# Input projection and mLSTM of a hybrid decoder layer: one program in place of two

## What was changed

`stage1` and `stage2` become one program, `stage12`. The eight token tiles get a buffer each and are loaded at once, interleaved with the first weights; the order of kinds is now mv, gates, qk, mo, q, k, v; there is one set of weights, loaded and split in quarters; a ring of four PSUM banks takes the products instead of six. The qk products stay on chip, in the tile that the convolution reads. The eight chunk steps are cut into seven pieces each, and every engine does one piece per half group of the 32 late products (mo, q, k, v), from the fifth half group on. The softmax attention and all later programs are as they were.

```diff
+    r1w = Region(A_W, 48 * KB)
+    WH1 = r1w.take("WH1", [P, KT, CH], f32r)
+    WL1 = r1w.take("WL1", [P, KT, CH], f32r)
+    RW = r1w.take("RW", [P, KT, CH])
-    xin = r1.take("xin", [P, 2, D])
-    xn = r1.take("xn", [P, 2, D])
+    xin = Region(A_W + 48 * KB, 32 * KB).take("xin", [P, TT, D])
...
-    KINDS = ("q", "k", "v", "mv", "qk", "mo")
+    KINDS = ("mv", "qk", "mo", "q", "k", "v")
+    LATE = [(n, j) for n in range(2, len(KINDS)) for j in range(TT)]
+    NL = len(LATE)
+    OUTS = [("mv", j) for j in range(TT)] + [("g", 0), ("g", 1)] + [("qk", j) for j in range(TT)] + [(KINDS[n], j) for n, j in LATE]
-    RING = 6
+    RING = 4
+    STEP0, SLOTS_A_STEP = 4, 7
+    def slot(h):
+        p = h - STEP0
+        return (p // SLOTS_A_STEP, p % SLOTS_A_STEP) if p >= 0 else (None, p)
+    AFTER = range(2 * NL, STEP0 + (TT + 1) * SLOTS_A_STEP)
...
             def _(sp):
+                def weights(n):
+                    for q in range(4):
+                        sp.dma_start(RW[:, 2 * q:2 * q + 2], w_in[:, 2 * q:2 * q + 2, COLS[n]:COLS[n] + CH]).then_inc(s_raw[q], 16)
...
+                sp.dma_start(xin[:, 0], x2[tok(0), :]).then_inc(s_x[0], 16)
                 sp.dma_start(wb1[:], A["attn_norm_w"][0].partition_broadcast(P)).then_inc(s_wb, 16)
+                for t in range(1, TT):
+                    sp.dma_start(xin[:, t], x2[tok(t), :]).then_inc(s_x[t], 16)
+                    if t <= 4:
+                        q = t - 1
+                        sp.dma_start(RW[:, 2 * q:2 * q + 2], w_in[:, 2 * q:2 * q + 2, COLS[0]:COLS[0] + CH]).then_inc(s_raw[q], 16)
...
             def _(act):
+                def split_hi(n, q):
+                    act.wait_ge(s_raw[q], 16 * (n + 1))
+                    if n >= 1:
+                        if q < 3:
+                            act.wait_ge(s_wused, 3 * (n - 1) + q + 1)
+                        else:
+                            act.wait_ge(s_out, OUT_OF[KINDS[n - 1], TT - 1] + 1)
+                    act.activation(WH1[:, 2 * q:2 * q + 2], RW[:, 2 * q:2 * q + 2], ACT.Copy).then_inc(s_whi, 1)
...
+                for u in range(NL):
+                    n, j = LATE[u]
+                    kind = KINDS[n]
+                    for hf in range(2):
+                        piece(*slot(2 * u + hf))
+                        if j == TT - 1 and n + 1 < len(KINDS):
+                            split_hi(n + 1, 2 * hf)
+                            split_hi(n + 1, 2 * hf + 1)
                     if kind in ("q", "k"):
...
             def _(dve):
+                conv(0)
+                conv(1)
+                silu(0)
+                conv(2)
+                for q in range(4):
+                    split_lo(2, q)
+                silu(1)
+                conv(3)
+                silu(2)
+                silu(3)
...
+                for u in range(NL):
+                    n, j = LATE[u]
+                    x, last = (KINDS[n], j), OUTS[OUT_OF["mo", 0] + u - 1]
+                    for hf in range(2):
+                        piece(*slot(2 * u + hf))
+                        if hf == 0 and last in NORMED:
+                            normed(last)
+                        if j == TT - 1 and n + 1 < len(KINDS):
+                            split_lo(n + 1, 2 * hf)
+                            split_lo(n + 1, 2 * hf + 1)
+                    if x in NORMED:
+                        sums(x)
...
             def _(pe):
+                def group(x, between=None):
...
+                    b = ps[4 + o % RING]
+                    for k in range(KT):
+                        if between is not None and k % 4 == 0:
+                            between(k // 4)
+                        if j == 0 and k % 2 == 0:
+                            pe.wait_ge(s_w, 4 * n + k // 2 + 1)
...
+                        if j == TT - 1 and k in (1, 3, 5):
+                            last.then_inc(s_wused, 1)
+                    last.then_inc(s_out, 1)
...
+                def piece(t, s):
+                    if t is None:
+                        if s == -4:
+                            pe.wait_ge(s_R, 1)
...
+                    elif t < TT:
+                        if s == 0:
+                            decays(t)
+                        if s == 1:
+                            keys(t)
+                        if s == 2:
+                            from_state(t)
+                            scores(t)
+                        if s == 4:
+                            from_chunk(t)
+                        if s == 5:
+                            update(t)
+                for t in range(4):
+                    turned(t)
+                for j in range(TT):
+                    pe.wait_ge(s_hT, j + 1)
+                    group(("mv", j))
+                    if j + 4 < TT:
+                        turned(j + 4)
...
+                for j in range(TT):
+                    group(("qk", j))
+                for u in range(NL):
+                    n, j = LATE[u]
+                    group((KINDS[n], j), lambda hf: piece(*slot(2 * u + hf)))
...
-    for stage_ in (stage1, stage2, stage3, stage4, stage6, stage7):
+    for stage_ in (stage12, stage3, stage4, stage6, stage7):
         run(stage_)
```

More of the change, by code:

```diff
@@ L104, in layer_kernel @@
     gt = r1b.take("gt", [P, S])
[L105 to L110, removed]
+    MY = Region(A_RAW, 16 * KB).take("MY", [P, TT, CH])
+    r1a = Region(A_W + 48 * KB, 16 * KB)
+    CV = r1a.take("CV", [P, 2, S])
+    SG = r1a.take("SG", [P, 2, S])
+    r2a = Region(A_W + 48 * KB, 16 * KB)
+    KTOK = r2a.take("KTOK", [P, 2, 2 * P])
+    QZ = r2a.take("QZ", [P, H, P])
+    WT = r2a.take("WT", [P, H, P])
+    PT = r2a.take("PT", [P, H, P])
+    mow = r2a.take("mow", [P, CH])
+    r1s = Region(A_RAW + 16 * KB, 16 * KB)
+    sqr = r1s.take("sqr", [P, D])
+    graw = r1s.take("graw", [P, KT, P])
+    U = Region(A_RAW + 16 * KB, 17 * KB).take("U", [P, 4, S + 3])
+    QKT = U[:, :, 3:S + 3]
     r1c = Region(A_RAW + 32 * KB, 16 * KB)
@@ L115, in layer_kernel @@
     R = r1c.take("R", [P, S])
-    graw = Region(A_W + 48 * KB, 4 * KB).take("graw", [P, KT, P])
-    sqr = Region(A_W + 52 * KB, 4 * KB).take("sqr", [P, D])
-    sq = r1.take("sq", [P, CH])
+    r2d = Region(A_RAW + 32 * KB + 64, 12 * KB - 64)
+    SELA = r2d.take("SELA", [P, H, P])
+    SELM = r2d.take("SELM", [P, H, P])
+    num = r2d.take("num", [P, H, VA])
+    kw = r2d.take("kw", [P, 2 * P])
+    r1 = Region(E0, left - (E0 - A_E))
+    SR = 3
+    stage = r1.take("stage", [P, SR, H, HD])
+    sq = r1.take("sq", [P, CH])
+    gb = r1.take("gb", [P, 1])
+    ssq = r1.take("ssq", [P, 2, H])
+    rsq = r1.take("rsq", [P, 2, H])
+    qkw = r1.take("qkw", [P, 2, HD])
+    VAU = r1.take("VAU", [P, 2, H, VA])
+    ysq = r1.take("ysq", [P, CH])
+    MOS = r1.take("MOS", [P, 2, CH])
+    CST = r1.take("CST", [P, 2, 4 * VA])
+    tmp = r1.take("tmp", [P, H, VA])
+    ex = r1.take("ex", [P, 4, TT, H])
+    cw = r1.take("cw", [P, 4, 4])
+    den = r1.take("den", [P, 2, H])
+    ysum = r1.take("ysum", [P, 2, H])
+    last_row = r1.take("last_row", [P, P])
+    MB = r1.take("MB", [P, TT + 1, H])
     bank_pairs = [nc.alloc_psum_tensor(f"banks{2 * i}_{2 * i + 1}", [P, 2 * CH], f32) for i in range(4)]
@@ new lines, in layer_kernel @@
+    READER = {"g": "dve", "q": "dve", "k": "dve", "v": "act", "mv": "act", "qk": "act", "mo": "act"}
+    RING = 4
+    FREED = []
+    for i, (kind, _) in enumerate(OUTS):
+        FREED.append((READER[kind], len([x for x in OUTS[:i + 1] if READER[x[0]] == READER[kind]])))
+    STAGED = [x for x in OUTS if x[0] not in ("g", "qk")]
+    STAGE_OF = {x: i for i, x in enumerate(STAGED)}
+    NORMED = {x: i for i, x in enumerate(x for x in OUTS if x[0] in ("q", "k"))}
+    STEP0, SLOTS_A_STEP = 4, 7
@@ L520, in stage2, with stored @@
+        def stored(eng, x):
+            i = STAGE_OF[x]
+            eng.wait_ge(s_sent[i % SR], 16 * (i // SR + 1))
         with nc.Block() as block:
@@ L529, in _ @@
-                for t in range(TT):
-                    if t >= 2:
-                        sp.wait_ge(s_mow, t - 1)
-                    sp.dma_start(MOS[:, t % 2], dMO[tok(t), :]).then_inc(s_mo[t % 2], 16)
+                for j in range(TT):
+                    if j == 1:
+                        sp.wait_ge(s_w, 4)
+                        weights(1)
+                    store(("mv", j))
+                sp.wait_ge(s_w, 8)
+                weights(2)
+                for u in range(NL):
+                    n, j = LATE[u]
+                    if j == 1 and n + 1 < len(KINDS):
+                        sp.wait_ge(s_w, 4 * (n + 1))
+                        weights(n + 1)
+                    for h in (2 * u, 2 * u + 1):
+                        piece(*slot(h))
+                    if u >= 1:
+                        store(OUTS[OUT_OF["mo", 0] + u - 1])
@@ L534, in _ @@
+                store(OUTS[-1])
+                for h in AFTER:
+                    piece(*slot(h))
+                for i in range(SR):
```

(267 more changed lines are left out.)

562 lines of the change are left out of this document (189 added, 373 removed).

## The computation

```python
h = rms_norm(x, attn_norm_w)                    # 1024 x 1024
proj = h @ w_in                                 # 1024 x 3096
(fq, fk, fv, ff, mq, mk, mv, mi, mf, mo) = jnp.split(proj, split_at, axis=-1)
...
qk = silu(causal_depthwise_conv(concat([mq, mk]), conv_w))      # 4 taps
m_log_f = log_sigmoid(mf + f_bias)
...
def step(carry, inp):                           # one chunk of tokens, 8 heads
    c_s, n_s, m = carry
    qc, kc, vc, ic, fc = inp
    bcum = jnp.cumsum(fc, axis=-1)
    dmat = bcum[..., :, None] - bcum[..., None, :] + ic[..., None, :]
    dmat = jnp.where(causal, dmat, -jnp.inf)
    inter = bcum + m[..., None]
    m_t = jnp.maximum(inter, jnp.max(dmat, axis=-1))
    w_inter = jnp.exp(inter - m_t)
    s = einsum('bhtd,bhsd->bhts', qc, kc) * jnp.exp(dmat - m_t[..., None])
    num = w_inter[..., None] * einsum('bhtd,bhde->bhte', qc, c_s) + einsum('bhts,bhse->bhte', s, vc)
    ...
    c_new = decay[..., None, None] * c_s + einsum('bhs,bhsd,bhse->bhde', wk, kc, vc)
    return (c_new, n_new, m_new), h_out
...
mlstm_y = head_group_norm(m_h, out_norm_w) * sigmoid(mo)
```

## The kernel as it stood

| | before |
|---|---|
| median of 3 runs | 2,490.43 us (2,489.78 to 2,492.59) |
| profiled execution, its own time | 2,485.36 us |
| its span in the profile | 2,483.6 us |
| granted clock of TensorE, mean | 0.931 |
| busy in the span: PE, DVE, ACT, POOL | 2,198.7, 1,632.8, 1,289.5, 478.7 us |
| first instruction of the next program (`stage3`) | 479.73 us |

### One profiled run, no edit

One profiled execution on the slowest core, in us unless ns is written; L12 is line 12 of the kernel. 1 busy time (PEld: TensorE's weight loads), 2 busy tenths in 40 slices (PEclk: granted clock), 3 DMA queues, 4 the chain that ended last, 5 costly groups with the idle time before them and its releaser, 6 DMA issues. The chain is left out here.

```text
span 2483.6 us, 37952 instructions
## 1 busy us (share of the span) xinstructions
PE 2198.7 (89%) x11963; PEld 1915.6 (77%) x11964; DVE 1632.8 (66%) x2002; ACT 1289.5 (52%) x1707; POOL 478.7 (19%) x582
## 2 busy tenths in 40 slices
PE   4899948598879869999999999999999999999960
PEld 3788837487868769898899889899777898788950
DVE  4330026565553467878877887777888878877757
ACT  4121114254442246667666676766767666666640
POOL 1340013422120011212211211111222112211114
PEclk9999979677789879999999999999999999999975
DMA  4032240131433557989977897987999979999768
GB/s 146 30 119 83 83 106 14 39 94 44 157 105 113 175 170 259 296 287 341 362 255 241 294 358 246 295 285 261 339 362 356 352 248 294 360 294 338 250 226 356
DMA packets 452047, 561.00 MB, mean 226 GB/s; under 512 B 61428, under 2 KB 340981, under 8 KB 451989
## 3 DMA queue, kind: packets, MB, share of 16 engines
q1 hardware_dynamic: 439989, 517.51, 63.6%
q0 software_dynamic: 12000, 42.74, 4.8%
HBM read 504.82 MB, written 55.31 MB: 226 GB/s over the span
## 5 line engine op out<-in xcount | busy, mean ns | idle before, releaser
L1202 DVE TENSOR_TENSOR VL<-RAW,VH 128x2048 fp32r<-128x2048 f32 x389 | 885.9, 2286 | 148.8 <-ACT VH L1197 148.7
L1197 ACT ACTIVATE VH<-RAW 128x2048 fp32r<-128x2048 f32 x390 | 725.8, 1906 | 88.7 <-DMA RAW<-in_expert_w_gate_up 53.4
L1934 PE MATMUL banks<-T,VH 128*128 128x384 f32 x1920 | 549.2, 360 | 8.0 <-ACT yb L1727 5.7
L1936 PE MATMUL banks<-T,VL 128*128 128x192 f32 x1680 | 421.9, 251 | 0.0
L1934 PEld LDWEIGHTS banks<-T,VH 128*128 128x128 f32 x1920 | 354.5, 189 | 11.3 <-issue 7.4
L1936 PEld LDWEIGHTS banks<-T,VL 128*128 128x128 f32 x1680 | 322.2, 192 | 0.3
L165 PE MATMUL banks<-VH,A 128*128 128x512 f32 x512 | 209.1, 408 | 7.0 <-DVE A L1773 6.9
L167 PE MATMUL banks<-VH,T 128*128 128x512 f32 x544 | 212.3, 390 | 0.0
L166 PE MATMUL banks<-VL,T 128*128 128x512 f32 x544 | 212.2, 390 | 0.0
L165 PE MATMUL banks<-VH,T 128*128 128x512 f32 x544 | 211.9, 390 | 0.0
L167 PE MATMUL banks<-VH,A 128*128 128x512 f32 x512 | 200.4, 391 | 0.0
(11 more groups left out here) (342 smaller groups left out, 3952.5 us busy)
## 6 DMA issues: line engine op xcount, KB each, us to landing
RAW<-in_expert_w_gate_up SPq DMA_DIRECT2D x264, 1024.0 KB, 7.7
RAW<-in_expert_w_down SPq DMA_DIRECT2D x130, 1024.0 KB, 8.9
RAW<-in_w_in SPq DMA_DIRECT2D x6, 2048.0 KB, 8.7
dY<-zeros SPq DMA_DIRECT2D x17, 512.0 KB, 5.7
dY<-yb SPq DMA_DIRECT2D x68, 128.0 KB, 9.5
dY<-yb SPq DMA_DIRECT2D x32, 256.0 KB, 9.7
xin<-in_x SPq DMA_DIRECT2D x8, 512.0 KB, 4.3
qks<-dK SPq DMA_DIRECT2D x16, 256.0 KB, 3.8
```

The lines of the kernel that those rows point to most:

```text
L1197: act.activation(VH[:, i, ks], RAW[:, i, ks], ACT.Copy).then_inc(s_hi, 1)
L1202: dve.tensor_tensor(VL[:, i, ks], RAW[:, i, ks], VH[:, i, ks].bitcast(f32), ALU.subtract).then_inc(s_w, 1)
L1934: last = pe.matmul(o[:, 0:2 * NW], VH[:, c % 3, k, col], T2[:, k], start=k == 0, stop=k == KT - 1)
L1936: pe.matmul(o[:, HI_ALL], VL[:, c % 3, k, col], T2[:, k, HI_ALL], start=False, stop=False)
```

## On the chip

Run time went down by 3.5%.

The changed kernel takes 2,401.03 us (median of 4 runs, 2,397.17 to 2,413.71) against 2,490.84 us: a ratio of 0.9648, 95% interval 0.9611 to 0.9684, so 3.5% less.

A forecast was written before the change was run, and what follows sets the result against it. TensorE was taken to bound the joined stage where the change acts: 18 + 4 + 276 + 8 + 75 + 8 + 6 us made 395 instead of 480 us, 85 us less, so 2,405 us, range 2,385 to 2,432 us.

The forecast's parts named there:

- that stretch: From 344 to 382 us in the kernel before: TensorE busy for 3.7 us while VectorE does the convolution.
- The opening: Start of the joined stage: first product at about 18 us, after four tiles and four weight quarters are loaded and split.
- The products: Projections of the joined stage: 1,200 matmuls at 0.23 us each, 276 us.
- The clock's rise: Joined stage: 4 us for TensorE's clock to rise.
- the four between products: Token transposes that lie between products in the joined stage: four, 8 us.
- The chunk steps: Chunk work put between half groups of products: about 75 us of TensorE at full clock.
- The waits: TensorE waiting at piece borders and weight changes in the joined stage: some 6 us.
- the tail: End of the joined stage: 8 us of last normalisation.
- nothing after it changes: Everything behind the joined stage was to keep its time, a change of zero.
- The forecast of the joined program: The whole joined stage was to take 395 us instead of 480 us, 85 us less.
- The way to end slower: Each of 56 pieces holds TensorE 1.5 us (84 us), clock at 0.88 adds 45 us: about 2,535 us; slower 0.04.

## Afterwards

### Why the prediction was right in its time, and where steps of it missed

The main cause is shown: time in which TensorE stood idle in the first two programs went to other work, and its own work stayed nearly as it was (busy for 2,191.2 us against 2,198.7). The joined program ends at 384.8 us where the two took 479.7 us. The 95 us consist of 41.9 us between the last projection and the first chunk step; 28.9 us of opening; 23.5 us in the chunk loop, where 10.6 us of last state and normalisation behind its last matmul now run beside products and the rest are waits and low clock; and 4.7 us of smaller waits; less 4.0 us of tail. With the old opening put back alone, the next program started 17.4 us later; with the chunk steps alone moved behind the last product, 70.8 us later. The 41.9 us are read from the traces: the prediction put that stretch, in which TensorE was nearly idle, down to VectorE's convolution, but 14.9 us of it passed before VectorE began, in the hand-over and in reading the qk products back from memory. That part is gone with the read-back, and the convolution now runs beside products. Moved behind the products together with the steps, half of the convolution stood in the open, and the next program started 14.8 us later than with the steps alone there.

- **The opening was put at 18 us, it is 21.99 us.** The gain was paid mostly further on: with the old opening put back the first product came 25.2 us later, at 47.2 us, and the next program started 17.4 us later; the difference is work and a wait that moved ahead of the first product or fell away.
- **The products were put at 276 us.** At their spacing of 0.227 us, 1,200 take 272 us. The clock's rise was put at 4 us; ten matmuls from 21.99 us to about 26 us start 0.43 us apart, which costs 2.1 us, and eight more from 53.6 us, after TensorE had waited 2.7 us, cost another 1.6 us. Of eight transposes, the four between products were put at 8 us and take 1.03 us each at full clock.
- **The chunk steps were put at 75 us and cost 74.2 us**, measured by taking them out from between the products: the last product then came 74.2 us earlier.
- **The waits were put at 6 us and are 4.1 us, the tail at 8 us and is 4.0 us,** because the last normalisation runs beside the last product and not behind it.
- **The step that failed is "nothing after it changes".** The forecast of the joined program, 395 us, was 10 us too long, mostly in the products, the transposes and the tail; the rest of the profiled execution was 8.7 us longer than before, 6.8 us of it in the softmax program, whose code is untouched. The two errors offset each other, which is why 2,405 us stood so near to 2,401 us: that nearness is luck. Over five kernels (before, changed, and the three with one or two parts put back) the softmax program took 241 to 260 us, longer as its granted clock fell from 0.76 to 0.68, with no order by the kind of work ahead of it. Whether the 6.8 us are chance or belong to the changed kernel stays open, as each kernel was profiled once. A forecast of one kernel's time has to carry that as spread.
- **The way to end slower did not come about.** The 56 pieces would each have had to hold TensorE for 1.5 us; in all they held it for 1.4 us, and the clock was 1.00 from 60 to 380 us. It was a real danger in one respect: cut as they are, the steps need the products around them. Behind the last product the same pieces took 17.3 us a step, against 10.4 us in the old loop that looked a step ahead. With the steps moved there alone, the kernel took 2,471.5 us; with the convolution moved there too, 2,492.1 us, no different from the kernel before (ratio 0.9999, 0.9977 to 1.0021), though its softmax program still started 9.3 us earlier.

What stays open: how much a whole convolution in the open would cost, since half of it ran beside the last products even when it was queued behind them; how the 41.9 us divide between the saved read-back and the hidden convolution when each is changed alone; what the smaller changes (four banks, weights in quarters, order of the kinds) are worth, which no run took back; and why the clock of the softmax program differs between kernels and runs.

### What to carry to other kernels

Where one engine bounds one program and stands idle in the next, add up its idle time from windows by stage, and price the merger as that idle time less the new tail: here 95 us were won, with the same matmuls. Ask of each idle stretch whether the change hides it or removes it, as with the read-back here. A serial chain can be cut into pieces that alternate with independent work of the bounding engine. Here that held TensorE for 1.4 us in all, with links of about 1 to 2.5 us on another engine, shorter than the work between two pieces (twelve matmuls at 0.227 us, 2.7 us); no run tried longer links. The same pieces with nothing between them can be slower than the loop they replace. When a sum for one stage is compared with a whole kernel's time, read the untouched stages too: errors in them can hide errors in the sum.

### What the runs showed of the hardware

The softmax program keeps TensorE busy for about 83% of its time with short matmuls (200.0 of 242 us in the kernel before), and its granted clock still jumps between two levels. Below are windows of the kernel before, from 520 us, then of the changed kernel, from 425 us, each beginning 40 us into that program: the stretch and its length, the busy time of PE, PEld, DVE, ACT and POOL with the number of instructions, the granted clock, the DMA share and GB/s.

```profile
520.00:540.00 20.00, 17.98 (x111) 16.66 (x110) 14.52 (x31) 11.92 (x34) 9.17 (x10) 0.77 0.30 69
540.00:560.00 20.00, 18.75 (x141) 16.34 (x140) 16.42 (x29) 13.60 (x34) 8.41 (x10) 1.00 0.39 91
```

```profile
425.00:445.00 20.00, 17.63 (x105) 16.30 (x104) 14.21 (x30) 11.92 (x33) 9.52 (x10) 0.76 0.29 67
445.00:465.00 20.00, 20.00 (x88) 19.42 (x89) 10.93 (x19) 8.39 (x22) 5.36 (x6) 0.50 0.28 66
465.00:485.00 20.00, 19.61 (x146) 17.76 (x144) 16.39 (x27) 13.30 (x31) 7.46 (x8) 0.96 0.28 67
```

In the first window the two are alike; then one goes on at 2.4 GHz with 141 matmuls in 20 us, the other at 1.2 GHz with 88, before it too rises. Over five kernels that program took 241 us at a mean granted clock of 0.76 and 260 us at 0.68. In the projections, too, the clock fell once: TensorE stood idle for 2.7 us until 52.34 us, and matmuls from 53.6 to 57.2 us started 0.43 us apart, those behind 0.227 us. The Trainium skill, "TensorE: Matmul & The Clock Gate", Part 1, says that the gate passes either half or all of the clock, and that the number of slow matmuls at the start of one kernel differs from run to run. The trace agrees on the first: whole windows stand at 0.50 or 1.00, and the window from 20 to 40 us of the changed kernel, at 0.84, holds matmuls 0.43 us apart up to 26 us and 0.227 us apart after. On the second no run here shows the first matmuls twice; over the whole kernel before, the mean granted clock of 15 runs went from 0.914 (2,503.6 us) to 0.930 (2,481.7 us).
